# Two attention heads in a step, with half of the gate and output products between the steps

## The edit

- Attention has 20 steps in place of 36 units: a step of a prompt block takes both heads of a pair. The scores of both heads stand side by side, their value products alternate between two groups of 64 output columns, and the copy of the transposed weights takes both heads at once.
- The pool maps are mixed in steps 0 to 3. From step 4 on, each step also holds one half (288 tokens) of a gate product, 24 matmuls, and one half of an output product, 12 matmuls. The sixteen halves of the pool branch have their place there. The attention branch's products follow attention, but for its first two gate halves, which stand in the step behind the last scores.
- The gate and output matrices come by 128 columns (512 KB and 256 KB) into five buffers, each split by one ScalarE and one VectorE instruction for the gate part and one each for the output part.
- `hn_hi` and `hn_lo` of the u projection are kept and used for the gates; the second split of `hnT` is gone. Several tiles have another place in memory. The eight expert matrices that are loaded ahead come in another order, with six of them behind the `w_o` product, where five were.

```diff
@@ -50,17 +50,19 @@
 
 
 
-FRONT = [("k", 0), ("q", 1), ("v", 0), ("u", 1), (("gate", 0, 0), 0), (("out", 0, 0), 1), (("gate", 0, 1), 3),
-         (("out", 0, 1), 5), (("gate", 1, 0), 0), (("out", 1, 0), 1), (("gate", 1, 1), 3), (("out", 1, 1), 5),
-         (("wo", 0), 0), (("wo", 1), 1)]
+FRONT = [("k", 0), ("q", 1), ("v", 0), ("u", 1), (("wo", 0), 0), (("wo", 1), 2)]
 SLOT_OF = dict(FRONT)
 COUNT_OF = {name: sum(s == slot for _, s in FRONT[:n + 1]) for n, (name, slot) in enumerate(FRONT)}
 LOADS = [sum(s == slot for _, s in FRONT) for slot in range(6)]
...
-PIECES_BEFORE = {name: sum(list(PIECES.values())[:n]) for n, name in enumerate(PIECES)}
+PIECES_BEFORE = {name: 4 * n for n, (name, _) in enumerate(FRONT)}
+
+COLS = 2 * KD
+HALF_TOK = TOK // 2
+G_BUFS = 5
+G_OF = [0, 1, 2, 0, 1, 2, 0, 1, 2, 0, 1, 3, 4, 1, 3, 4]
+G_BEFORE = [sum(b == G_OF[m] for b in G_OF[:m]) for m in range(COLS)]
+G_SAME = [max([-1] + [a for a in range(m) if G_OF[a] == G_OF[m]]) for m in range(COLS)]
 
...
+UNITS = [(pair, block) for pair in range(PAIRS) for block in range(TILES)]
+NU = len(UNITS)
+HEADS_OF = [1 if block == FRAME_TILES else 2 for _, block in UNITS]
+Z_BEFORE = [sum(HEADS_OF[:n]) for n in range(NU + 1)]
+GATES_FROM = 4
+GATES_IN_UNITS = NU - GATES_FROM
 KEYS = [META + P * (b + 1) for b in range(FRAME_TILES)] + [PAST + SAMP]
...
+        def columns_high(m):
+
+            g = G_OF[m]
+            nc.scalar.wait_ge(g_loaded[g], 32 * (G_BEFORE[m] + 1))
+            nc.scalar.activation(g_high[g][:, :, :], g_raw[g][:, :, :], ACT.Copy).then_inc(g_split_high, 1)
+            nc.scalar.activation(p_high[g][:, :, :], p_raw[g][:, :, :], ACT.Copy).then_inc(g_split_high, 1)
+
+        def columns_low(m):
+
+            g = G_OF[m]
+            nc.vector.wait_ge(g_split_high, 2 * m + 1)
+            nc.vector.tensor_tensor(g_low[g][:, :, :], g_raw[g][:, :, :], g_high[g][:, :, :].bitcast(F32),
+                                    ALU.subtract).then_inc(g_split_low, 1)
+            nc.vector.wait_ge(g_split_high, 2 * m + 2)
+            nc.vector.tensor_tensor(p_low[g][:, :, :], p_raw[g][:, :, :], p_high[g][:, :, :].bitcast(F32),
+                                    ALU.subtract).then_inc(g_split_low, 1)
+
+        def gate_bank(f):
+
+            return banks(7 if f < GATES_IN_UNITS + 2 or f % 2 == 0 else 3, 0, HALF_TOK)
+
+        def out_bank(f):
+
+            return banks(6 if f < GATES_IN_UNITS or f % 2 == 0 else 4, 0, HALF_TOK)
+
...
+                sp.dma_start(p_raw[g][:, :, :], outs[m // KD][:, :, mt * P:(mt + 1) * P]).then_inc(g_loaded[g], 16)
+
             for t in range(0, TILES, 2):
                 if t < FRAME_TILES:
                     sp.dma_start(xr[:, t, :], x_prompt[0, t * P:(t + 1) * P, :]).then_inc(x_loaded[t], 16)
                 else:
...
+            sp.wait_ge(*v_done)
+            load_columns(0)
+            load_columns(1)
+            sp.wait_ge(u_made, KW)
+            load_columns(2)
+            for m in range(3, 11):
+                sp.wait_ge(p_made, 2 * G_SAME[m] + 2)
+                load_columns(m)
+            sp.wait_ge(pv_out, NU)
+            sp.wait_ge(k_stored, 16 * 6)
+            sp.wait_ge(v_stored, 16 * 6)
+            load_columns(11)
+            load_columns(12)
+            sp.wait_ge(p_made, 2 * 9 + 2)
+            load_matrix(("wo", 0), wo[:, :, 0:BANK])
+            for m in (13, 14):
+                sp.wait_ge(p_made, 2 * G_SAME[m] + 2)
+                load_columns(m)
+            sp.wait_ge(p_made, 2 * G_SAME[15] + 2)
+            load_columns(15)
+            sp.wait_ge(p_made, 2 * 13 + 2)
+            load_matrix(("wo", 1), wo[:, :, BANK:D])
 
...
-            for kind, e, done in (("up", 1, (g_made, 2 * KD)), ("down", 3, (p_made, 2 * KD)), ("down", 0, None),
-                                  ("gate", 0, (o_made, TILES)), ("up", 0, None), ("gate", 1, None), ("down", 2, None),
-                                  ("down", 1, (y_stored, 16 * TILES))):
+            for kind, e, done in (("down", 3, (g_made, 2 * COLS)), ("down", 0, (p_made, 2 * COLS)),
+                                  ("gate", 0, (o_made, TILES)), ("up", 0, None), ("down", 2, None), ("up", 1, None),
+                                  ("gate", 1, (logits_made, TILES)), ("down", 1, (y_stored, 16 * TILES))):
                 if (kind, e) == ("gate", 0):
...
-                if n >= 3:
-                    act.wait_ge(AT_made, n - 2)
-                act.activation(beta[:, n % 3, FIRST[b]:CW], z, ACT.Sigmoid, scale=HD ** -0.5)
                 if n >= 2:
-                    act.wait_ge(a_ready, n - 1)
-                act.activation(keep[:, n % 2, FIRST[b]:CW], z, ACT.Sigmoid, scale=-HD ** -0.5).then_inc(gates_done, 1)
+                    act.wait_ge(AT_made, n - 1)
+                for hh in range(HEADS_OF[n]):
+                    z = banks(0, score_start(b, hh), score_start(b, hh) + KEYS[b])
+                    act.wait_ge(z_made, Z_BEFORE[n] + (HEADS_OF[n] if b == FRAME_TILES - 1 else hh + 1))
+                    act.activation(beta[:, n % 2, hh, FIRST[b]:CW], z, ACT.Sigmoid, scale=HD ** -0.5)
+                    if n >= 1:
+                        act.wait_ge(a_ready, Z_BEFORE[n - 1] + min(hh + 1, HEADS_OF[n - 1]))
+                    act.activation(keep[:, hh, FIRST[b]:CW], z, ACT.Sigmoid, scale=-HD ** -0.5).then_inc(gates_done, 1)
 
...
+            def gate_out(f):
+
+                act.wait_ge(g_made, f + 1)
+                if f >= 4:
+                    act.wait_ge(merged, f - 3)
+                act.activation(sg[:, f % 4, :], gate_bank(f), ACT.Sigmoid).then_inc(g_out, 1)
 
...
-            mixed(0)
-            for k in range(KD):
-                act.activation(hnT_hi[:, k, 0:TOK], hnT[:, k, 0:TOK], ACT.Copy).then_inc(hnT_high, 1)
-            for g in range(1, KW):
-                mixed(g)
-
-            for m in range(2 * KD):
-                act.wait_ge(g_made, m + 1)
-                if m >= 2:
-                    act.wait_ge(merged, m - 1)
-                act.activation(sg[:, m % 2, :], banks(4 * (m % 2), BANK - TOK // 2, BANK + TOK // 2),
-                               ACT.Sigmoid).then_inc(g_out, 1)
-                if m == 1:
-                    for k in range(KW):
-                        act.activation(sb_hi[:, k, :], sbT[:, k, :], ACT.Copy).then_inc(sb_high, 1)
-                split_late(split_high, m)
-
-            act.wait_ge(g_made, 2 * KD)
-            for k in range(KD):
...
+                    transposed(n - 1)
+                if n < KW:
+                    mixed(n)
+                if n == GATES_FROM:
+                    columns_high(2)
+                if n >= 8 and n % 2 == 0 and n // 2 - 1 <= 9:
+                    columns_high(n // 2 - 1)
+
+            def merged_split(k):
+                act.wait_ge(merged, 2 * (KD + k) + 2)
                 act.activation(merged_hi[:, k, :], mergedT[:, k, :], ACT.Copy).then_inc(merged_high, 1)
-                if k == KD - 2:
-                    split_high(("wo", 1), (0, 1))
+
+            gate_out(2 * KD + 1)
+            act.wait_ge(p_made, 2 * KD)
+            for k in range(KW):
+                if k == 3:
+                    act.wait_ge(pv_out, NU)
+                act.activation(sb_hi[:, k, :], sbT[:, k, :], ACT.Copy).then_inc(sb_high, 1)
+            act.wait_ge(v_stored, 16 * 6)
+            act.wait_ge(k_stored, 16 * 6)
+            for m in range(KD, COLS):
+                if m > KD:
+                    gate_out(2 * m)
+                    gate_out(2 * m + 1)
+                if m < COLS - 2:
+                    columns_high(m + 2)
+                if m > KD + 1:
+                    merged_split(m - KD - 2)
+                if m in (KD + 3, KD + 4):
+                    split_high(("wo", 0), (0, 1) if m == KD + 3 else (2, 3))
+            merged_split(KD - 2)
+            split_high(("wo", 1), (0, 1))
+            merged_split(KD - 1)
             split_high(("wo", 1), (2, 3))
 
             for t in range(TILES):
...
+            def half_columns(out, high, low, x_high, x_low, chunks, f):
+
                 for k in range(chunks):
-                    if ready is not None:
-                        pe.wait_ge(ready, k + 1)
                     for part, (w, x) in enumerate(((high, x_high), (high, x_low), (low, x_high))):
-                        for j in range(2):
-                            out = banks(bank, BANK - cols // 2, BANK) if j == 0 else banks(bank + 1, 0, cols // 2)
-                            last = pe.matmul(out, w[:, k, m * P:(m + 1) * P], x[:, k, j * cols // 2:(j + 1) * cols // 2],
-                                             start=(k + part == 0), stop=(k == chunks - 1 and part == 2))
+                        last = pe.matmul(out, w[:, k, :], x[:, k, tokens(f)], start=(k + part == 0),
+                                         stop=(k == chunks - 1 and part == 2), skip_group_check=True)
                 return last
+
+            def gate_half(f):
+
+                m, g = f // 2, G_OF[f // 2]
```

(211 more changed lines are left out.)

341 lines of the change are left out of this document (150 added, 191 removed).

## The program it belongs to

```python
hn = rms_norm(h, norm_mix)                       # 16 meta + 512 prompt + 64 sample rows, D = 1024
u, q, k, v, g_pool, g_sb = jnp.split(hn @ w_in, IN_SPLITS, axis=-1)   # 512 x4, then 1024 x2
pool_out = multiscale_pool(u, ...)               # trailing means, then 4 maps of 128 x 128
z = einsum('bqhd,bkhd->bhqk', q, k) * 64 ** -0.5 # 8 heads of 64, blocks of 128 queries
log_keep = where(mask, log_sigmoid(-z), 0.0)
after = cumsum(log_keep, axis=3, reverse=True) - log_keep
a = where(mask, exp(log_sigmoid(z) + after), 0.0)
sb_out = einsum('bhqk,bkhd->bqhd', a, v)
merged = sigmoid(g_pool) * (pool_out @ w_pool_out) + sigmoid(g_sb) * (sb_out @ w_sb_out)
h = h + merged @ w_o
h = h + hier_moe(rms_norm(h, norm_ffn), ...)     # 32 experts, 512 wide, top 2 of one group of 8
```

## The kernel as it stood

| stage | from, to (us) | PE busy | clock | DMA | GB/s |
|---|---|---|---|---|---|
| attention | 150 to 282 | 124.08 | 0.77 | 0.12 | 40 |
| gate and output products | 294 to 437 | 143.00 | 1.00 | 0.21 | 74 |
| last splits ahead of w_o | 437 to 447 | 9.65 | 1.00 | 0.76 | 254 |
| w_o, norm, router logits | 447 to 514 | 63.47 | 0.96 | 0.49 | 185 |
| routing | 514 to 540 | 7.34 | 0.50 | 0.88 | 365 |
| first expert | 550 to 560 | 9.14 | 0.99 | 0.46 | 158 |
| second expert | 570 to 580 | 10.00 | 1.00 | 1.01 | 398 |

### Its profile

How to read it: one execution, slowest core, us unless ns; L and a number is a source line. 1 busy time by engine, 2 the same in 40 slices (tenths; PEclk the granted TensorE clock), 3 DMA queues, 4 the chain that set the end, 5 groups by cost and what they waited for, 6 DMA issues and landing times.

```text
span 1071.1 us, 11574 instructions
## 1 busy us (share of the span) xinstructions
PE 902.3 (84%) x4588; PEld 548.1 (51%) x4588; DVE 260.3 (24%) x463; ACT 239.9 (22%) x428; POOL 141.7 (13%) x232
## 2 busy tenths in 40 slices
PE   1999999999899999999279977777887777878873
PEld 1777875656699999887233322222322222323221
DVE  2564155544441232632700000000000000000000
ACT  3432233544631221410011111101111011111110
POOL 4010032000000000100022211212112111121110
PEclk9999986967999999999579999889998989899897
DMA  9032242000003304561939999999999999999991
GB/s 298 18 125 79 79 157 88 1 1 1 2 1 119 119 10 149 192 241 68 396 128 364 403 403 400 413 402 404 411 402 413 404 405 410 401 412 402 411 384 29
DMA packets 51508, 255.53 MB, mean 239 GB/s; under 512 B 5507, under 2 KB 5539, under 8 KB 26896
## 3 DMA queue, kind: packets, MB, share of 16 engines
q1 hardware_dynamic: 39680, 230.24, 52.9%
q0 software_dynamic: 10464, 23.74, 8.5%
q10 hardware_dynamic: 1328, 1.05, 0.4%
HBM read 242.82 MB, written 15.86 MB: 242 GB/s over the span
## 4 chain that ended last, share of the span: by engine, by line
PE 56%; DMA 31%; DVE 6%; ACT 2%; issue 2%; SPq 1%; POOL 0%; ACTq 0%; DVEq 0%; POOLq 0%
DMA ring<-in_w_up_dram 28%; PE ps L974 16%; PE ps L1222 15%; PE ps L949 4%; PE ps L950 4%; PE ps L951 4%; PE ps L1092 2%; PE ps L1242 2%; PE ps L1041 2%; DMA ring<-in_w_in_dram 2%; PE ps L1094 1%; DVE keep L1420 1%; DVE ring_r L400 1%; PE ps L1040 1%; PE ps L1069 1%
## 5 line engine op out<-in xcount | busy, mean ns | idle before, releaser
L1222 PE MATMUL ps<-ring,xT 128*64 128x512 f32 x1024 | 263.2, 673 | 68.7 <-DMA ring<-in_w_up_dram 62.7
L1222 PEld LDWEIGHTS ps<-ring,xT 128*64 128x64 f32 x1024 | 84.3, 154 | 246.3 <-issue 246.3
L1655 DVE TENSOR_TENSOR hid<-silu,ps 128x256 f32<-128x256 f32 x32 | 13.5, 421 | 467.8 <-ACT silu L889 467.8
L1242 PE MATMUL ps<-ring,hidT 128*64 128x512 f32 x480 | 109.6, 597 | 16.9 <-issue 16.9
L974 PE MATMUL ps<-hnT_hi,ring_r 128*128 128x288 f32 x512 | 91.2, 295 | 0.1
L889 ACT ACTIVATE silu<-ps 128x256 f32<-128x256 f32 x32 | 12.3, 384 | 289.8 <-PE ps L1222 289.8
L974 PEld LDWEIGHTS ps<-hnT_hi,ring_r 128*128 128x128 f32 x512 | 76.0, 188 | 0.5 <-issue 0.5
L1242 PEld LDWEIGHTS ps<-ring,hidT 128*64 128x64 f32 x480 | 37.9, 136 | 67.9 <-issue 67.9
L653 POOL DMA_INDIRECT out_y_dram<-yb,out_rows x32 | 51.3, 1602 | 132.6 <-ACT yb L894 132.6
L400 DVE TENSOR_TENSOR ring_r<-ring,ring_r 128x1024 fp32r<-128x1024 f32 x48 | 58.2, 1245 | 22.2 <-ACT ring_r L392 22.2
L949 PE MATMUL ps<-ring_r,hn_hi 128*128 128x512 f32 (+1 forms) x120 | 49.0, 408 | 12.7 <-DVE ring_r L400 12.7
(11 more groups left out here) (264 smaller groups left out, 1167.4 us busy)
## 6 DMA issues: line engine op xcount, KB each, us to landing
ring<-in_w_up_dram SPq DMA_DIRECT2D x32, 2048.0 KB, 23.7
ring<-in_w_gate_dram SPq DMA_DIRECT2D x32, 2048.0 KB, 18.6
ring<-in_w_down_dram SPq DMA_DIRECT2D x30, 2048.0 KB, 24.1
ring<-in_w_in_dram SPq DMA_DIRECT2D x8, 2048.0 KB, 8.5
ring<-in_w_o_dram SPq DMA_DIRECT2D x2, 2048.0 KB, 9.4
spare<-in_w_down_dram SPq DMA_DIRECT2D x2, 2048.0 KB, 22.1
ring<-in_w_pool_out_dram SPq DMA_DIRECT2D x2, 1024.0 KB, 8.7
ring<-in_w_sb_out_dram SPq DMA_DIRECT2D x2, 1024.0 KB, 7.5
```

The costliest lines, as they stand in the source:

```text
L1222: last = pe.matmul(out, xT[:, odd, k % (KD // 2), k // (KD // 2), :], w[:, k, :, s * F // 2:(s + 1) * F // 2], start=(k == 0), stop=(k == ...
L1242: last = pe.matmul(banks(6 + odd, 0, BANK, SLOTS, s * SLOTS), hidT[:, k % (KF // 2), k // (KF // 2), :], w[:, k, s * HALF_D:(s + 1) * HALF ...
```

## On the chip

New time over old: 0.958, so faster.

The changed kernel took 1025.84 us (median of four, 1025.7 to 1026.0), the kernel before beside it 1068.2 us: a ratio of 0.958, with a 95% interval of 0.953 to 0.964, and 42.4 us less. The forecast was 1012 us, with a range of 994 to 1038. The profiled executions have spans of 1023.6 and 1071.1 us; the latter is one of the longer runs of the kernel before, so that their difference, 47.5 us, is some 5 us more than that of the medians. No trace shows where in that longer run the 5 us lie.

A forecast was written before the change was run, and what follows sets the result against it. TensorE was taken as the bound: 154 + 80 + 72 + about 8 us ends attention at 314, + 72 + 5 starts w_o at 391 against 447; these 56 us less, carried to the end, gave 1012 us, range 994 to 1038.

The forecast's parts named there:

- Full clock in the mixed steps: Attention: its 132 us at a granted clock of 0.77 are about 101 us at full clock, held up by dense matmuls.
- The rival that the prediction named: Mixed steps keep TensorE's clock at half: w_o starts near 545 us, kernel about 1165 us; chance of slower 0.05.
- Pairing: Attention's scores and values: two heads on separate quadrants halve their time, saving about 20 us at full clock.
- The sum up to the w_o product: Attention ends at 314 us; w_o starts at 391 us against 447, 56 us less.
- the 1152 matmuls of the products: Gate and output products stay at 143.7 us: 72 us in sixteen steps, 72 us behind attention.
- 80 + 8: Attention: about 80 us of work left, plus about 8 us of new stalls in first four and last two steps.
- 5 us for the last splits: Between the products behind attention and the w_o product: 5 us added for the last splits.
- the shift should carry through to the end: Behind w_o nothing shortens; experts start when the first ring slot comes free, so the 56 us lead should last.
- One more expert matrix: Behind w_o: one more matrix fits in the idle stretch of DMA before the first expert ends.

## Review

### Why the prediction was right, and where it was too generous

**Main cause.** The kernel went from 1068.2 to 1025.84 us because TensorE, which sets the pace, got less work and lost its waits and its low clock. Three parts were measured by undoing each in the changed kernel. With the gate and output products put back behind attention the kernel took 1050.84 us, 25.0 more. With the value products of the two heads in turn it took 1044.57, 18.7 more, and with the scores of three of the four query blocks in turn 1033.7, 7.9 more. The parts are not to be added up as shares of the whole: with the products put back, sigmoids and scans pace some of the steps, and fewer TensorE microseconds are probably worth less there, which no run measured. The stage between attention and the products (282 to 294 us), in which `hnT` was split again and the pool mixed, is gone too; no run undid that alone. Not all of its 12 us are saved: TensorE was busy for 10.8 of them, 6.7 on 49 matmuls of the gate and output products, which the changed kernel still makes, and most of the rest on the pool mixing, which now stands in the first steps.

**Full clock in the mixed steps: right.** The prediction took the 132 us of attention at a granted clock of 0.77 as work of 101 us that the products would let run at full clock. The changed kernel shows 1.00 from 175 to 312 us with TensorE busy all the time. With the products behind attention the clock was 0.87 from 175 to 251 us, and TensorE busy for 62 of 76 us, so that the 25.0 us hold both waits and clock. The rival that the prediction named, mixed steps that stay at half clock and 1165 us, did not come about.

**Pairing: right in kind, somewhat small in size.** It was put at 20 us, from one head's score that took as long as two heads' on separate quadrants; the two runs that undid the alternation give 18.7 + 7.9 = 26.6 us. The scores of the longest block were undone in neither; they were largely issued one head after the other already, and gained less than half. The Trainium skill, on TensorEngine Tiling (Array Packing), Key Properties, says that different tiles can run their weight loads and matmuls in parallel. The traces agree: 16 records of both heads in 1.02 us when they alternate, and two times 1.02 us when they don't.

**The sum up to the w_o product: right in total, by two errors that cancel.** Attention was to end at 314 us and ended at 312.6, and of the forecast lead of 56 us 57.9 were there at the first w_o matmul (440.62 to 382.72 us). But the terms were off. The prediction priced the 1152 matmuls of the products at 143.7 us, from a row of the chain that holds only 1080 of them; all 1152 kept TensorE busy for 153.5 us in the kernel before. In the changed kernel 528 of them take 70.3 us behind attention, and the 624 in the mixed steps are about 83 us by the same rate, an estimate: some 153 us where 144 were allowed. What is left for attention and its stalls, from 154 to 312.6 us, is then about 75 us, where 80 + 8 were allowed. Over both stages the products took some 9 us more than was allowed and attention with its stalls some 12 less, so that the products ended at 382.9 us where the forecast has 386: that the total fits is luck in part. The forecast also counted its lead from 447 us, where the chain reaches the w_o product again; the first matmul ran at 440.62. As 5 us for the last splits were added on the side after as well, the difference of the two starts hardly suffers.

**The step that failed: "the shift should carry through to the end".** It was taken that nothing behind the w_o product changes. But around the last product four loads now start within 6.4 us: two expert matrices of 2 MB each (379.74 and 382.92 us), then the rows of h (383.47), and last gain_ffn, the gain of the second norm (386.12), behind h in the same queue. The change made this in two places. It moved SyncE's wait for h to land, `sp.wait_ge(h_loaded, 16 * TILES)`, from in front of the first expert matrix to behind the second, so that the first one starts before h and gain_ffn, where it started 7.2 us after gain_ffn. And h, which was loaded when the last gate was made, now waits for the last output product, because its place in memory holds gate and output columns. gain_ffn took 14.8 us to land, 8.2 us before; the first addition to h came 18.3 us behind the first w_o matmul, 12.5 us before; TensorE stood still for 6.2 us, and its clock fell to 0.68 around it. With the two expert matrices held back until gain_ffn had landed, and nothing else changed, the kernel took 1017.23 us, 8.6 less, and the first addition came 12.9 us behind the first w_o matmul, with h still loaded late. So it is the early start of the matrices that cost the time, and the late load of h next to nothing at this place. The 8.6 us are the largest part of the 13.8 us by which the forecast of 1012 us was short. By a page of the Trainium skill, DMA: Bandwidth & Descriptors, Queues, rings and completion order, each of the 16 engines takes packets in turn from the queues that have work for it. The trace agrees as far as it goes: gain_ffn landed in 9.5 us in place of 14.8 when the other queue was quiet; the order of the packets no row shows.

**What stays open.** The gather of the first expert's rows took 4.99 us in place of 2.97, with the DMA engines busy all the time in the last 10 us ahead of it (480 to 490 us, share 1.01), where their share had been 0.66 in the kernel before (530 to 540 us). One more expert matrix now comes behind the w_o product; the prediction took it for free. That it costs these 2 us was not tried. Some 5 us of the difference between the lead in the traces and that of the medians is only that the profiled run of the kernel before is a longer one; how much of it is in the 57.9 us at the w_o product is not known.

### What to carry to other kernels

Where a stage of short dependent steps leaves its matmul engine waiting or at a low clock, fill the steps with dense independent products, and at the same time let small matmuls on separate halves of the array alternate: here, with the engine as the bound, the second was worth 26.6 us. Then follow the lead through each stage behind: here 57.9 us at the next product were 52.0 one addition later. Prefetches that start at the moment when a stage ends should stand behind the small transfers that this stage's successor needs at once; one wait in the prefetching queue was worth 8.6 us, and the kernel before had had such a wait. Last, count what a row of the profile holds before using it as a price: 1080 matmuls were not the 1152 of the stage.

### What the runs showed of the hardware

- Two fp32 matmuls on separate halves of the array's columns take the time of one when they alternate (value products of block 3: 1.02 us for both heads, 1.02 us for each in turn), and so do two on separate halves of its rows, also with all 128 output columns each (scores of block 1: 0.86 us for both, 0.85 us for each in turn). In turn, they do not overlap, though the program puts no wait between them.
- A gate half costs 3.2 us between attention's fp32 matmuls of 64 rows or columns, as it does in a long run: 24 times 133 ns, 70.3 us for the 528 matmuls behind attention. In the timeline a change from products to scores shows as 0.23 us from one start to the next (204.57 to 204.80 us) in place of 0.13; what all such changes cost together, no run isolates.
- A busy TensorE isn't a TensorE at full clock. In the kernel before, attention ran for stretches at a granted clock of 0.50, 1.2 GHz, while the profile called the engine busy all the time:

```profile
230.00:240.00 10.00, 10.00 (x33) 5.30 (x34) 4.13 (x5) 3.53 (x8) 0.00 (x0) 0.50 0.00 0
```

Of the same kernel, ten microseconds of the product stage at full clock, with 78 records, all of fp32r, in place of 33, most of them of fp32:

```profile
300.00:310.00 10.00, 10.00 (x78) 10.00 (x77) 3.47 (x6) 6.21 (x9) 0.00 (x0) 1.00 0.01 2
```
